# State mixer of a two-block network: rows of bounds reach all partitions by DMA instead of by selecting matmuls

## The diff under test

The rows no longer go through TensorE, PSUM and ScalarE. SyncE stores `gates.M` to memory outside once, and then loads one row of it into all 128 partitions for each run, two ahead of the runs and each later one when the run before last has read its buffer. The two row buffers now lie over `gates.M` and its neighbour `em`; hence the waits for the store and for `gate_cols`. ScalarE and VectorE wait for the load instead of the copy.

```diff
@@ class Cells @@
+        self.bounds = Z.nc.dram_tensor("bounds", (64, TOK), F32).ap()
@@
-        self.Mb = buf("bound_rows", [P, 2, TOK])
+        self.Mb = Z.buffer("bound_rows", [P, 2, TOK], 24 * TOK * ROW)
@@
+    def bounds_in(self, n):
+        return self.Z.mix["bounds_odd" if n % 2 else "bounds_even"]
+
+    def bounds_there(self, eng, n):
+        eng.wait_ge(self.bounds_in(n), 16 * (n // 2 + 1))
+
     def sync(self, sp):
-        Z = self.Z
+        Z, on = self.Z, self.Z.mix
+
+        def spread(n):
+            h, d = self.RUNS[n]
+            if n >= 2:
+                sp.wait_ge(on["cell_decays"], 6 * (n - 1))
+                sp.wait_ge(on["cell_masked"], 6 * (n - 1))
+            sp.dma_start(self.Mb[:, n % 2], self.bounds[32 * d + h].partition_broadcast(P)).then_inc(self.bounds_in(n), 16)
+        sp.wait_ge(on["gate_rows"], 1)
+        sp.dma_start(self.bounds, self.gates.M).then_inc(on["bounds_kept"], 16)
+        sp.wait_ge(on["bounds_kept"], 16)
+        sp.wait_ge(on["gate_cols"], 1)
+        for n in range(2):
+            spread(n)
         sp.wait_ge(Z.evacuated, self.last + 1)
         sp.dma_start(Z.K["consts"][0:64, 4], self.dram["filter_w"][:, 0:P]).then_inc(Z.mix["network_in"], 16)
         sp.dma_start(Z.K["rstd"][0:33], self.dram["positions"]).then_inc(Z.mix["network_in"], 16)
         sp.wait_ge(Z.mix["network_in"], 32)
+        for n in range(2, 8):
+            spread(n)
@@ def tensor @@
-        def spread(n):
-            h, d = self.RUNS[n]
-            if n:
-                pe.wait_ge(on["bounds_copied"], n)
-            else:
-                pe.wait_ge(on["gate_cols_copied"], 2)
-            sel = K["ident"][0:64, 32 * d + h:32 * d + h + 1].broadcast_to([64, P])
-            for seg, (a, w) in enumerate(SEGS):
-                mm = pe.matmul(Z.spread_ps[:, seg, 0:w], sel, self.gates.M[:, a:a + w], start=True, stop=True)
-            mm.then_inc(on["bounds_spread"], 1)
@@
-        spread(0)
         pe.wait_ge(Z.evacuated, self.last + 1)
@@
-                if m == 2 and n + 1 < 8:
-                    spread(n + 1)
                 pe.wait_ge(on["cell_weights"], 6 * n + m + 1)
@@ def scalar @@
-        def copy_rows(n):
-            act.wait_ge(on["bounds_spread"], n + 1)
-            if n >= 2:
-                act.wait_ge(on["cell_weights"], 6 * (n - 1))
-            for seg, (a, w) in enumerate(SEGS):
-                last = act.activation(Mb[:, n % 2, a:a + w], Z.spread_ps[:, seg, 0:w], ACT.Copy)
-            last.then_inc(on["bounds_copied"], 1)
-            act.wait_ge(on["bounds_copied"], n + 1)
@@
-        copy_rows(0)
@@
+                if m == 0:
+                    self.bounds_there(act, n)
@@
-                if m == 3 and n + 1 < 8:
-                    copy_rows(n + 1)
@@ def vector @@
-            dve.wait_ge(on["bounds_copied"], n + 1)
+            self.bounds_there(dve, n)
```

More of the change, by code:

```diff
@@ L2426 @@
 class Cells(Stage):
-    COUNTS = ["v_cells_turned", "v_cells_copied", "bounds_spread", "bounds_copied", "cell_scores", "cell_scores_copied",
+    COUNTS = ["v_cells_turned", "v_cells_copied", "bounds_kept", "bounds_even", "bounds_odd", "cell_scores", "cell_scores_copied",
               "cell_masked", "cell_decays", "cell_weights", "cell_weights_used", "cells_out", "cells_step", "cell_squares",
```

## The computation

```
def mlstm_chunkwise(q, k, v, ig, lf, state):
    ...
        b = jnp.cumsum(fc, axis=-1)
        dlog = jnp.where(causal, b[..., :, None] - b[..., None, :] + ic[..., None, :], -jnp.inf)
        inter = b + m[..., None]
        m_t = jnp.maximum(inter, jnp.max(dlog, axis=-1))
        w_in = jnp.exp(dlog - m_t[..., None])
        w_st = jnp.exp(inter - m_t)
        s = jnp.einsum('bhtd,bhsd->bhts', qc, kc) * w_in
        num = jnp.einsum('bhts,bhsd->bhtd', s, vc) + w_st[..., None] * jnp.einsum('bhve,bhte->bhtv', C, qc)
        den = jnp.sum(s, axis=-1) + w_st * jnp.einsum('bhe,bhte->bht', nv, qc)
        h = num / jnp.maximum(jnp.abs(den), jnp.exp(-m_t))[..., None]
    ...

def mlstm_out(h, og, norm_g):
    B, H, L, d = h.shape
    t = jnp.swapaxes(h, 1, 2)
    t = t * lax.rsqrt(jnp.mean(t * t, axis=-1, keepdims=True) + RMS_EPS)
    t = t.reshape(B, L, H * d) * norm_g.astype(F32)
    return (t * jax.nn.sigmoid(og.astype(F32))).astype(og.dtype)
```

## The kernel as it stood

| what | value |
|---|---|
| time, median of 3 executions | 3151.86 us (3151.39 to 3158.9) |
| profiled execution: its time, its span | 3150.72 us, 3148.9 us |
| busy over the span: PE, DVE, ACT | 3027.2, 1874.9, 1128.4 us |
| stretch 1642 to 1655 us (13 us, inside a backward run): PE, DVE, ACT busy | 12.45, 6.30, 7.78 us |
| stretch 1655 to 1725 us (70 us): PE, DVE, ACT busy | 53.64, 50.36, 40.61 us |
| stretch 1632 to 1642 us: mean granted clock of TensorE | 0.83 (1.00 in the stretches around it) |
| L2504, selecting matmuls: records, busy | 32, 12.4 us |
| L2573, copies of rows: count, busy | 16, 7.0 us |
| SyncE's wait at L2489, before it issues the first load of `Cells` | 15.3 us |

### Its profile

One profiled execution on the slowest core, in us unless ns is written; L12 is line 12 of the kernel. 1 busy time (PEld: TensorE's weight loads), 2 busy tenths in 40 slices (PEclk: granted clock), 3 DMA queues, 4 the chain that ended last, 5 costly groups with the idle time before them and its releaser, 6 DMA issues. The chain is left out here.

```text
span 3148.9 us, 39874 instructions
## 1 busy us (share of the span) xinstructions
PE 3027.2 (96%) x16330; PEld 2681.3 (85%) x16330; DVE 1874.9 (60%) x2825; ACT 1128.4 (36%) x1668; POOL 89.2 (3%) x72
## 2 busy tenths in 40 slices
PE   7989999999999999999997899999999999999998
PEld 5778888887788888899985499999999978799997
DVE  5755775856665878765647755542553365465464
ACT  4554322234454222343345223321322345343232
POOL 0031000000140000000000000000000000000000
PEclk9998999999999999999999999999999999999999
DMA  3110554521102555412100121121121210223222
GB/s 126 54 34 27 187 176 139 195 93 54 48 14 100 195 180 188 158 64 106 61 29 1 58 94 61 61 70 58 61 70 65 88 50 1 76 92 103 86 100 82
DMA packets 73217, 275.83 MB, mean 88 GB/s; under 512 B 7851, under 2 KB 11499, under 8 KB 71884
## 3 DMA queue, kind: packets, MB, share of 16 engines
q1 hardware_dynamic: 73036, 273.28, 25.9%
HBM read 264.86 MB, written 8.39 MB: 87 GB/s over the span
## 5 line engine op out<-in xcount | busy, mean ns | idle before, releaser
L122 PE MATMUL banks<-normed_hi,weights_hi 128*128 128x384 f32 (+2 forms) x2672 | 885.8, 337 | 0.0
L123 PE MATMUL banks<-normed_lo,weights_hi 128*128 128x384 f32 (+2 forms) x2672 | 883.1, 336 | 0.0
L104 ACT ACTIVATE weights_hi<-weights_raw 128x1024 fp32r<-128x1024 f32 (+3 forms) x365 | 395.6, 1084 | 1239.7 <-PE banks L125 1194.6
L125 PE MATMUL banks<-normed_hi,weights_lo 128*128 128x384 f32 (+2 forms) x2672 | 741.9, 337 | 0.0
L110 DVE TENSOR_TENSOR weights_lo<-weights_raw,weights_hi 128x1024 fp32r<-128x1024 f32 (+3 forms) x365 | 462.8, 1268 | 144.0 <-ACT weights_hi L104 140.8
L123 PEld LDWEIGHTS banks<-normed_lo,weights_hi 128*128 128x128 f32 x2672 | 504.6, 189 | 27.4
L122 PEld LDWEIGHTS banks<-normed_hi,weights_hi 128*128 128x128 f32 x2672 | 502.5, 188 | 27.6
L125 PEld LDWEIGHTS banks<-normed_hi,weights_lo 128*128 128x128 f32 x2672 | 472.0, 189 | 27.4
L123 PE MATMUL banks<-hidden_lo,weights_hi 128*128 128x512 f32 (+1 forms) x880 | 323.0, 367 | 0.0
L122 PE MATMUL banks<-hidden_hi,weights_hi 128*128 128x512 f32 (+1 forms) x880 | 323.0, 367 | 0.0
L125 PE MATMUL banks<-hidden_hi,weights_lo 128*128 128x512 f32 (+1 forms) x880 | 294.7, 367 | 0.0
(11 more groups left out here) (439 smaller groups left out, 4207.6 us busy)
## 6 DMA issues: line engine op xcount, KB each, us to landing
weights_raw<-in_w_up SPq DMA_DIRECT2D x176, 512.0 KB, 3.4
ada_tiles<-in_ada SPq DMA_DIRECT2D x96, 512.0 KB, 3.5
weights_raw<-in_w_down SPq DMA_DIRECT2D x64, 704.0 KB, 4.0
weights_raw<-in_w_in SPq DMA_DIRECT2D x67, 512.0 KB, 3.4
weights_raw<-in_w_out SPq DMA_DIRECT2D x32, 512.0 KB, 3.4
x_kept<-x SPq DMA_DIRECT2D x2, 3072.0 KB, 10.9
x<-x_kept SPq DMA_DIRECT2D x1, 3072.0 KB, 10.0
weights_raw<-in_mla_down SPq DMA_DIRECT2D x6, 512.0 KB, 3.5
```

The lines of the kernel that those rows point to most:

```text
L104: act.activation(self.hi[:, n % 2, 0:w], self.raw[:, n % 2, 0:w], ACT.Copy).then_inc(self.high_ready, 1)
L122: pe.matmul(out, self.hi[:, s, m], xh, start=k == 0, stop=False)
L123: pe.matmul(out, self.hi[:, s, m], xl, start=False, stop=False)
L125: mm = pe.matmul(out, self.lo[:, s, m], xh, start=False, stop=k == kt - 1)
```

## Expected

TensorE, busy 96% of the span, was taken to pace the backward runs, VectorE mostly the forward runs; gains of 4.5 + 1.8 + 1.4 + 0.8 = 8.5 us gave 3143.4 us, range 3138.5 to 3150.

## Timing with the edit

The edit hardly moved the run time (-0.3%).

The kernel after took 3144.91 us (median of 7 executions, 3141.27 to 3146.94) against 3151.86 us before (median of 7, 3148.33 to 3159.26): a ratio of 0.997, with a 95% interval of 0.9958 to 0.9981. The profiled execution took 3141.82 us.

A forecast was written before the change was run, and what follows sets the result against it.

The forecast's parts named there:

- Backward runs: State mixer, backward runs with a next head: the selection's own time on TensorE returns, 1.5 us in each of three, 4.5 us.
- Forward runs: State mixer, forward runs: VectorE's idle time above 0.33 us returns, 1.8 us in the first, 1.4 us in the third.
- its low clock: First forward run: perhaps about 0.8 us more gain, as TensorE ran there at a mean granted clock of 0.83.
- The first row's selection and copy: Ahead of the mixer's first run: they lie mostly in waits for other work, so removing them gains nothing.
- Transfers: State mixer: the store and eight broadcast loads of 384 KB should be hidden, costing nothing.
- The strongest way to the slower side: Row loads landing after some 15 us, six rows 3 us late: 18 us lost, 3161 us; slower by over 0.3%: 0.06.

## Afterwards

### Why the prediction was right, and where it was off

**The outcome.** The forecast was 3143.4 us, 8.5 us below before, most likely within 0.3%. Measured were 3144.91 us, 6.95 us below, at a ratio of 0.997 (0.9958 to 0.9981). That interval is a gain of some 6 to 13 us, so the medians confirm the sign and the order of the gain and no more; its parts are read from stretches of the traces. The main cause is TensorE's selections. With the selecting matmuls alone put back, their product unread and nothing copied by ScalarE, the kernel took 3152.9 us, a ratio of 0.9999 to the kernel before: all of the gain was gone. With ScalarE's copies alone put back it kept most of it, 3147.51 us and 0.9983. The forecast's sum was some 1.5 us too high. Its 8.5 us lie close to the 8.62 us that the shortened stretches gained, but partly by luck: three terms were off by 0.4 to 0.9 us in opposite directions. What the kernel lost elsewhere was missing.

**Backward runs: right.** The forecast took 1.5 us for each of the three backward runs that also make the next head's scores: the selection's time on TensorE, and not the 3.43 us that VectorE had waited. Each gained 1.68 us (14.10 to 12.42, and twice 13.72 to 12.04). The three came to 5.04 us against 4.5 forecast. The long wait was a poor measure, since it ran through ScalarE, which waited for the selection, copied for 0.87 us and only then took up the next scores, while TensorE, busy for 12.2 of 13.7 us, set the pace. The selection alone brings these runs back to 14.10 and 13.7 us; the copies alone leave them at 12.43 and 12.04.

**Forward runs: right in place, off in size.** The forecast read them from VectorE's waits: of the four forward runs, 2.6 us in the first (1.8, and 0.8 for its low clock), 1.4 in the third and nothing in the other two. The first gained 1.96 us (10.34 to 8.38), the third 1.18 (11.14 to 9.96), and the other two stayed at 9.75. The most mis-sized term is the first one's, 2.6 for 1.96. The forecast missed that the third forward run is the same case: its mean clock before was 0.85 and the first one's 0.83, while the other two had 1.00. At the full clock a selection there fits into the time before VectorE's next weights are ready; when the clock had fallen, the same products took about 4 us and not 2.7, and the selection came to stand ahead of products for which VectorE's weights already waited.

**The first row's selection and copy: nearly right.** They lie ahead of the first run, and the forecast took nothing for them. The stretch from the start of the mixer to VectorE's first multiplication gained 0.44 us (13.42 to 12.98), all of which the copies alone take away again (13.42).

**Transfers: right.** The forecast said that the store and the eight loads are hidden. A row of 3 KB sent to 128 partitions landed in 3.3 us in the median, a weight tile of 512 KB in 3.4, and the third run's row was issued 13 us before it was read. With all of the old work put back beside the transfers, the eight runs took 91.82 us against 91.78 before, and the ratio was 1.0. The strongest way to the slower side, loads of some 15 us, did not happen. The Trainium skill, "DMA: Bandwidth & Descriptors", in its section on the anatomy of one DMA, fits a transfer (on GpSimd's path) as about 2.0 us fixed plus its bytes at 436 GB/s; for 393,216 bytes that makes an estimate of 2.9 us. The trace is a little above it, with 3.3 us on SyncE's queue.

**The missing step.** The forecast counted what was gained, 8.5 us, and put at nothing what the kernel gives back where TensorE's clock falls. The gains came to 8.62 us (1.96 + 3 x 1.68 + 1.18 + 0.44). The last run, where nothing was removed, grew from 9.26 to 9.79 us; its clock was 0.83 after and 1.00 before, and in both kernels with one part put back (selections or copies) it was 1.00 and 9.26 or 9.25 us again. In all six traces the two go together: 9.25 to 9.27 us at 1.00 in four, 9.79 us at 0.83 in two. The stretch behind it, up to the next stage, grew from 12.80 to 13.83 us, with the clock at 0.59 and not 0.73. Of the transposes in it, done in two groups of 12 matmul records, the first group took 2.82 us in both kernels, the second 1.77 us before and 2.79 after. That leaves 8.62 - 0.53 - 1.03 = 7.06 us. The next stage's first matmuls also took 2.79 us against 1.47. With six unread matmuls put into TensorE's wait of 6.71 us ahead of the transposes, the first group took 1.74 us in place of 2.82, the second 2.38, and the stretch 13.41 us. So there the time given back is the clock's, at least in part. The Trainium skill, "TensorE: Matmul & The Clock Gate", section "What's actually happening", has the array's clock set by how busy it has been recently, with 1.2 and 2.4 GHz as its two levels. The kernel with the six matmuls agrees as far as their work kept the clock up, from 0.59 in the mean of this stretch to 0.85.

**What stays open.** Which stretches fall to a low clock is not settled. Of the forward runs it was two of four before, all four after, and all four also with the selections alone put back, though TensorE's work in a forward run is then that of the kernel before, and its wait ahead of the first products of the second forward run is 2.46 us in all of them. With the selections alone the mixer took 120.75 us in its trace, against 118.00 before and 110.94 after: 2.75 us more than before, with less work, by this pattern. Behind the last run TensorE waited 6.7 us in every kernel but the one with the six matmuls. Yet the second group of transposes took 1.77 us in the three that do the selections and 2.79 us in the two that don't; in one of these two, with the copies alone, the last run itself had kept a clock of 1.00 (9.25 us, and 13.82 behind it). Each pattern is read from one trace of its kernel. Nor do the times of the whole resolve the 1 or 2 us that the clock takes; they rest on the stretches alone.

### What to carry to other kernels

Price removed work by the engine that paces the stretch, not by the longest wait that ends on it: here 3.43 us of waiting held 1.68 us of gain, about the 1.55 us of one selection on TensorE. A row of numbers that all partitions need, known a run ahead, can come by DMA through memory outside and, as here, cost nothing that shows if SyncE has nothing else to do then. And when work is taken off TensorE in a stretch where it already waits, look at the granted clock there and in what follows, before and after.

### What the runs showed of the hardware

One 3 KB row of memory outside, read 128 times, landed about as fast as a weight tile of distinct data: 384 KB in 3.1 to 4.7 us, median 3.3, against 3.4 for the tile's 512 KB. Writing it beside work on three engines changed none of the mixer's eight runs by more than 0.01 us. The pattern of low clocks came again in two executions of different kernels with the same work on the engines: the kernel before, and the kernel with all its work put back beside the loads, timed on different occasions, had 0.83 and 0.84 in the first run, 1.00 in the next three, and durations equal to 0.01 us. With the selections alone it was another in three forward runs: the clock fell from 0.83 to 0.70 in the first and from 1.00 to 0.84 in the second and fourth, and they took 1.0, 1.1 and 1.0 us more.
